# Dilated attention in a decoder trunk: heads worked in pairs on the halves of TensorE's array, with another order on VectorE and ScalarE

## The diff under test

Scores and outputs are made for both heads of a pair and tile in one go, with the heads alternating matmul by matmul. One pair's scores fill both PSUM pairs of banks, so the next pair's scores wait for both maxima. VectorE scales both units of a pair first and then takes both maxima of the next pair; ScalarE copies both transposed units first and then exponentiates the next two. The transposed probabilities get four buffers, two of them in the tile of the layer norm's vectors, whose third load therefore waits for the last outputs.

```diff
-        soft = sb("soft", [P, 2, 4])
+        soft = sb("soft", [P, 4, 4])
...
-        probT = view(2 * NG * SEQ).rearrange("p (b n) -> p b n", b=2)
+        probT2 = view(2 * NG * SEQ).rearrange("p (b n) -> p b n", b=2)
+        probT = [probT2[:, 0, :], probT2[:, 1, :], gb[:, 0, 0:NG * SEQ], gb[:, 1, 0:NG * SEQ]]
...
+                if n == 2:
+                    pool.wait_ge(o_ps, H // 2 * TT)
                 for v, vec in enumerate((ln_g, ln_b)):
                     pool.dma_start(gb[:, v, :], ...)
...
-            def scores(n):
-                pair, t, h = units[n]
-                r = slice(HD * h, HD * h + HD)
-                if n >= 2:
-                    pe.wait_ge(max_ok, n - 1)
+            def scores(m):
+                pair, t = units[m]
+                if m >= 1:
+                    pe.wait_ge(max_ok, 2 * m)
                 w = (t + 1) * P
-                o = banks(2 * (n % 2), 2).rearrange("p (g k) -> p g k", k=SEQ)
                 for g in range(NG):
                     c = g * (AW // P) + pair
-                    last = pe.matmul(o[:, g, 0:w], qryT[r, c, t * P:(t + 1) * P], keyT[r, c, 0:w], start=True, stop=True)
+                    for h in range(2):
+                        r = slice(HD * h, HD * h + HD)
+                        o = banks(2 * h, 2)[:, g * SEQ:g * SEQ + w]
+                        last = pe.matmul(o, qryT[r, c, t * P:(t + 1) * P], keyT[r, c, 0:w], start=True, stop=True)
                 last.then_inc(sc_ps, 1)
...
-            def outputs(n):
-                pe.wait_ge(pT_ok, n + 1)
+            def outputs(m):
+                pe.wait_ge(pT_ok, 2 * m + 2)
...
                         j = g * w + k
-                        c = g * AW + (2 * pair + h) * HD
-                        last = pe.matmul(ps[HD * h:HD * h + HD, 6 + m % 2, 0:P], val[:, k, c:c + HD],
-                                         probT[:, n % 2, j * P:(j + 1) * P], ...)
+                        for h in range(2):
+                            c = g * AW + (2 * pair + h) * HD
+                            last = pe.matmul(ps[HD * h:HD * h + HD, 6 + m % 2, 0:P], val[:, k, c:c + HD],
+                                             probT[(2 * m + h) % 4][:, j * P:(j + 1) * P], ...)
...
-            for n in range(N + 3):
-                if 2 <= n < N:
-                    scores(n)
-                if 2 <= n < N + 2:
-                    turn_probs(n - 2)
-                if n >= 3:
-                    outputs(n - 3)
+            for m in range(len(units)):
+                if m + 1 < len(units):
+                    scores(m + 1)
+                turn_probs(2 * m)
+                if m:
+                    outputs(m - 1)
+                turn_probs(2 * m + 1)
+            outputs(len(units) - 1)
...
-            for n in range(TT * H + 2):
-                if n < TT * H:
-                    exp_unit(n)
-                if n >= 2:
-                    copy_probs(n - 2)
+            for n in range(2):
+                exp_unit(n)
+            act.wait_ge(tok_ok, 4)
+            for m in range(TT * H // 2):
+                for h in range(2):
+                    copy_probs(2 * m + h)
+                for h in range(2):
+                    if m + 1 < TT * H // 2:
+                        exp_unit(2 * m + 2 + h)
...
-            for n in range(N + 4):
-                if 2 <= n < N:
-                    maximum(n)
-                if 1 <= n <= N:
-                    divide(n - 1)
-                if n >= 4 and (n - 4) % 2 == 1:
-                    keep_outputs((n - 4) // 2)
+            for m in range(H // 2 * TT):
+                for h in range(2):
+                    divide(2 * m + h)
+                for h in range(2):
+                    if m + 1 < H // 2 * TT:
+                        maximum(2 * m + 2 + h)
+                if m >= 2:
+                    keep_outputs(m - 2)
+            for m in range(H // 2 * TT - 2, H // 2 * TT):
+                keep_outputs(m)
```

More of the change, by code:

```diff
@@ L552, in _ @@
             values(0, NG - 1)
-            units = [(pair, t, h) for pair in range(H // 2) for t in range(TT) for h in range(2)]
-            def scores(n):
-                pair, t, h = units[n]
-                r = slice(HD * h, HD * h + HD)
-                if n >= 2:
-                    pe.wait_ge(max_ok, n - 1)
+            units = [(pair, t) for pair in range(H // 2) for t in range(TT)]
+            def scores(m):
+                pair, t = units[m]
+                if m >= 1:
+                    pe.wait_ge(max_ok, 2 * m)
                 w = (t + 1) * P
-                o = banks(2 * (n % 2), 2).rearrange("p (g k) -> p g k", k=SEQ)
                 for g in range(NG):
                     c = g * (AW // P) + pair
-                    last = pe.matmul(o[:, g, 0:w], qryT[r, c, t * P:(t + 1) * P], keyT[r, c, 0:w], start=True, stop=True)
+                    for h in range(2):
+                        r = slice(HD * h, HD * h + HD)
+                        o = banks(2 * h, 2)[:, g * SEQ:g * SEQ + w]
+                        last = pe.matmul(o, qryT[r, c, t * P:(t + 1) * P], keyT[r, c, 0:w], start=True, stop=True)
                 last.then_inc(sc_ps, 1)
             def turn_probs(n):
-                pair, t, h = units[n]
+                w = units[n // 2][1] + 1
                 pe.wait_ge(prob_ok, n + 1)
@@ L573, in turn_probs @@
                     pe.wait_ge(pT_ok, n)
[L574 to L578, removed]
-                last.then_inc(pT_ps, 1)
-            def outputs(n):
-                pair, t, h = units[n]
-                pe.wait_ge(pT_ok, n + 1)
-                m = n // 2
-                if h == 0 and m >= 2:
+                for m in range(NG * w):
+                    last = pe.transpose(banks(4, 2)[:, m * P:(m + 1) * P], masked[n % 4][:, m * P:(m + 1) * P], ident)
+                last.then_inc(pT_ps, 1)
+            def outputs(m):
+                pair, t = units[m]
+                pe.wait_ge(pT_ok, 2 * m + 2)
+                if m >= 2:
                     pe.wait_ge(o_ok, m - 1)
@@ L590, in outputs @@
                         j = g * w + k
-                        c = g * AW + (2 * pair + h) * HD
-                        last = pe.matmul(ps[HD * h:HD * h + HD, 6 + m % 2, 0:P], val[:, k, c:c + HD],
-                                         probT[:, n % 2, j * P:(j + 1) * P], start=(j == 0), stop=(j == NG * w - 1))
+                        for h in range(2):
+                            c = g * AW + (2 * pair + h) * HD
+                            last = pe.matmul(ps[HD * h:HD * h + HD, 6 + m % 2, 0:P], val[:, k, c:c + HD],
+                                             probT[(2 * m + h) % 4][:, j * P:(j + 1) * P], start=(j == 0),
+                                             stop=(j == NG * w - 1))
                 last.then_inc(o_ps, 1)
@@ L597, in _ @@
             scores(0)
-            scores(1)
             values(1, NG - 1)
             pe.wait_ge(v_ok, NG + 1)
-            N = len(units)
-            for n in range(N + 3):
-                if 2 <= n < N:
-                    scores(n)
-                if 2 <= n < N + 2:
-                    turn_probs(n - 2)
-                if n >= 3:
-                    outputs(n - 3)
+            N = 2 * len(units)
+            for m in range(len(units)):
[6 more added lines that the diff above has]
+            outputs(len(units) - 1)
             pe.wait_ge(o_ok, H // 2 * TT)
@@ L852, in exp_unit @@
                 act.activation(masked[n % 4][:, 0:w], masked[n % 4][:, 0:w], ACT.Exp, scale=SCALE,
-                               bias=soft[:, n % 2, 1:2], accum_out=soft[:, n % 2, 2:3]).then_inc(exp_ok, 1)
+                               bias=soft[:, n % 4, 1:2], accum_out=soft[:, n % 4, 2:3]).then_inc(exp_ok, 1)
             def copy_probs(n):
@@ L857, in copy_probs @@
                 act.wait_ge(pT_ps, n + 1)
-                if n >= 2:
-                    act.wait_ge(o_ps, n - 1)
-                act.copy(probT[:, n % 2, 0:w], banks(4, 2)[:, 0:w]).then_inc(pT_ok, 1)
-            for n in range(TT * H + 2):
-                if n < TT * H:
-                    exp_unit(n)
-                if n >= 2:
-                    copy_probs(n - 2)
+                if n >= 4:
+                    act.wait_ge(o_ps, n // 2 - 1)
+                act.copy(probT[n % 4][:, 0:w], banks(4, 2)[:, 0:w]).then_inc(pT_ok, 1)
+            for n in range(2):
[7 more added lines that the diff above has]
+                        exp_unit(2 * m + 2 + h)
             round_piece(expert_w, 0)
@@ L1107, in maximum @@
                 w = (t + 1) * P
-                dve.wait_ge(sc_ps, n + 1)
+                dve.wait_ge(sc_ps, n // 2 + 1)
                 if n >= 4:
@@ L1114, in maximum @@
                 chain.link(dve.tensor_tensor_reduce(out=dst, in0=src, in1=m, scale=1.0, scalar=-3.0e38,
-                                                    op0=ALU.add, op1=ALU.max, accum_out=soft[:, n % 2, 0:1]))
```

(10 more changed lines are left out.)

## What the kernel has to compute

```python
ATT_GROUPS = ((128, 1), (512, 4), (2048, 16))   # window, dilation
HEAD_DIM, HEADS_PER_GROUP = 64, 8
# for each group g and head h, over the keys of its dilated window:
s = q @ k.T * HEAD_DIM ** -0.5
s = where(band_mask, s, -inf)
lse = logsumexp(s); o = softmax(s) @ v
# the three groups are merged by softmax over their lse:
w = softmax(stack(lses)); o = sum_g w[g] * o[g]
mix = o @ w_o
```

## Baseline

| | before |
|---|---|
| time, median of 3 (range) | 1535.49 us (1533.68 to 1538.57) |
| profiled execution: time / span | 1540.25 us / 1538.5 us |
| granted clock, mean | 0.983 |
| PE, DVE, ACT busy in the span | 97%, 75%, 60% |
| attention, first scores of the loop to last outputs | 421.3 to 475.8 us |
| narrow unit: exponential / sum read / scaling / copy, mean | 0.617 / 0.186 / 0.420 / 0.458 us |
| reciprocal, mean | 0.153 us |

### Profiler output for the unedited kernel

The page is one execution under the profiler, slowest core; times in us unless marked ns, Lnnn a source line. Parts: engine busy times, 40 slices in busy tenths (PEclk is TensorE's granted clock), DMA queues, the critical chain, the costliest instruction groups (busy, mean ns, idle before and its releaser), DMA issues.

```text
span 1538.5 us, 18865 instructions
## 1 busy us (share of the span) xinstructions
PE 1485.3 (97%) x7912; PEld 1259.8 (82%) x7912; DVE 1160.8 (75%) x861; ACT 923.9 (60%) x689; POOL 7.0 (0%) x16
## 2 busy tenths in 40 slices
PE   8999999999999999999999999999999999999994
PEld 7979999989877788788788878878878878887883
DVE  4576444664455788888888898888888888988885
ACT  4444333353445477677677667767767776767771
POOL 0000000000000000000000000000000000000000
PEclk9999999999989899999999999999999999999997
DMA  9645555545501699999899989989999989998980
GB/s 323 234 144 192 191 173 190 183 164 192 191 0 56 230 356 383 318 354 377 320 352 381 371 302 364 375 317 360 370 328 351 377 326 352 357 376 315 351 326 29
DMA packets 207139, 432.75 MB, mean 281 GB/s; under 512 B 6796, under 2 KB 54372, under 8 KB 207060
## 3 DMA queue, kind: packets, MB, share of 16 engines
q1 hardware_dynamic: 205764, 427.04, 77.9%
q0 software_dynamic: 1296, 4.62, 0.9%
HBM read 430.58 MB, written 1.05 MB: 281 GB/s over the span
## 4 chain that ended last, share of the span: by engine, by line
PE 91%; DVE 5%; ACT 1%; issue 1%; DMA 0%; DVEq 0%; SPq 0%; ACTq 0%
PE ps L407 28%; PE ps L409 27%; PE ps L408 27%; PE ps L637 2%; PE ps L665 2%; DVE wl L942 1%; PE ps L566 1%; PE ps L592 1%; DVE chl L1246 1%; PE ps L578 1%; PE ps L645 1%; PE ps L646 1%; DMA raw<-in_a_w_in_dram 0%; ACT chh L901 0%; DVE arena L1039 0%
## 5 line engine op out<-in xcount | busy, mean ns | idle before, releaser
L942 DVE TENSOR_TENSOR wl<-raw,wh 128x2048 fp32r<-128x2048 f32 x357 | 814.8, 2290 | 242.3 <-ACT wh L745 241.2
L745 ACT CAST wh<-raw 128x2048 fp32r<-128x2048 f32 x357 | 682.2, 1914 | 337.8 <-PE ps L409 334.8
L407 PE MATMUL ps<-wh,parts 128*128 128x512 f32 x1480 | 584.9, 395 | 15.0 <-DVE wl L942 11.8
L409 PE MATMUL ps<-wh,parts 128*128 128x512 f32 x1480 | 576.8, 390 | 0.0
L408 PE MATMUL ps<-wl,parts 128*128 128x512 f32 x1480 | 576.0, 389 | 0.0
L407 PEld LDWEIGHTS ps<-wh,parts 128*128 128x128 f32 x1480 | 278.0, 188 | 77.7 <-DVE wl L942 15.6
L409 PEld LDWEIGHTS ps<-wh,parts 128*128 128x128 f32 x1480 | 277.8, 188 | 59.0
L408 PEld LDWEIGHTS ps<-wl,parts 128*128 128x128 f32 x1480 | 278.2, 188 | 54.5
L407 PE MATMUL ps<-chh,wh 128*128 128x256 f32 x736 | 209.4, 285 | 5.5 <-DVE wl L942 4.4
L408 PE MATMUL ps<-chl,wh 128*128 128x256 f32 x736 | 208.8, 284 | 0.0
L409 PE MATMUL ps<-chh,wl 128*128 128x256 f32 x736 | 208.8, 284 | 0.0
(11 more groups left out here) (140 smaller groups left out, 662.4 us busy)
## 6 DMA issues: line engine op xcount, KB each, us to landing
raw<-in_moe_w_gate_dram SPq DMA_DIRECT2D x104, 1024.0 KB, 7.0
raw<-in_moe_w_up_dram SPq DMA_DIRECT2D x96, 1024.0 KB, 7.1
raw<-in_moe_w_down_dram SPq DMA_DIRECT2D x88, 1024.0 KB, 6.7
arena<-in_moe_w_down_dram SPq DMA_DIRECT2D x24, 1024.0 KB, 6.6
arena<-in_moe_w_up_dram SPq DMA_DIRECT2D x16, 1024.0 KB, 7.2
raw<-in_a_w_in_dram SPq DMA_DIRECT2D x12, 1024.0 KB, 12.3
raw<-in_kv_w_dram SPq DMA_DIRECT2D x12, 1024.0 KB, 5.1
raw<-in_ffn_w_gate_dram SPq DMA_DIRECT2D x11, 1024.0 KB, 5.3
```

What stands on the lines that cost most here:

```text
L407: pe.matmul(out, sh, mh, start=start, stop=False)
L409: return pe.matmul(out, sl, mh, start=False, stop=stop)
L745: act.copy(wh[:, phase.split(k), :], phase.raw(k)).then_inc(high_ok, 1)
L942: dve.tensor_tensor(wl[:, s, :], phase.raw(k), wh[:, s, :].bitcast(F32), ALU.subtract).then_inc(low_ok, 1)
```

## Expected

TensorE was taken to bound the attention at 12.44 us a head pair; a new loop of 10.5 us would save about 8 us over four pairs, cut to 6 for weight loads, giving 1529.5 us, range 1523 to 1541.

## Timing with the edit

Change in run time: -0.55%.

| | before | after |
|---|---|---|
| time, median of 4 (range) | 1535.59 us (1533.68 to 1538.57) | 1527.71 us (1526.87 to 1528.50) |
| ratio, 95% interval | | 0.9945 [0.9929, 0.9961] |
| profiled execution: time / span | 1540.25 / 1538.5 us | 1528.50 / 1526.7 us |
| granted clock, mean | 0.983 | 0.986 |
| PE, DVE, ACT busy in the span | 97%, 75%, 60% | 96%, 76%, 60% |

The kernel became 7.9 us faster. The two profiled executions differ by more, 11.8 us: the profiled one of before took 1540.25 us, more than any of its four timed ones, and has a stretch at the 1.2 GHz level in the attention. The last experiment gives an execution at the usual time, without that stretch, and the comparison by stage is made with it.

What follows compares the result with a forecast made beforehand.

Steps and rivals of the forecast that it cites:

- TensorE bounds the attention before: Attention stage before: one head pair repeats every 12.44 us on the chain, nearly all of it matmul time.
- matmuls on different halves overlap: Scores and outputs: if neighbours on different row or column halves overlap, a pair's 9.1 us shrinks towards 4.6.
- a loop through ScalarE, VectorE and TensorE takes over: Attention after: TensorE stops being the bound, because both copies of a pair precede the next exponentials; 10.5 us a pair.
- The length of that loop: New attention loop: wide tile 5.8 us, narrow tile 4.7, together 10.5 us a pair against 12.44.
- The terms for the handovers and for the last copy of each tile: New loop's sum: in the wide tile's 5.8 us, last copy 0.79 and some 0.6 for handovers.
- four pairs save four times the difference of the periods: Attention: 10.5 us a pair against 12.44, so four pairs save about 8 us.
- The 8 us that the loop was said to save: Attention: about 8 us saved over four pairs by the new loop, before any deduction.
- The forecast of 6 us: Whole kernel: weight loads that don't overlap would leave about half the gain, so 6 us is taken off.
- the gain would stay behind the attention: After the attention: what follows is bound by TensorE too, so the gain should stay.
- The normalisation vectors that are loaded late: Late load of the normalisation vectors: claimed to have some 15 us of slack.
- the change without any overlap would lose 2 us: Attention loop with 2.9 us of wide outputs and 3.0 us waiting for scores: 12.9 us a pair, 2 us lost.
- The way to slower that was named: Attention: TensorE idles, clock stays at 1.2 GHz, about 13.9 us a pair, kernel 1541 us; chance of slower 0.20.

Runs made afterwards that it cites:

- The last experiment: The kernel before, with no edit, profiled once more: 1535.77 us (median of 8), its profiled execution 1536.17 us.

## Afterwards

### Why the prediction came out right, and which of its steps did not

The main cause of the 7.9 us: the output matmuls of the two heads lie on different column halves of TensorE's array, and issued in turn they run side by side. Outputs of a wide tile took 2 x 1.45 us before and 1.46 us after, for both heads; their records start 7 ns apart, then 102, where they stood 109 ns apart. With the heads worked one after the other and all else as in the change, the kernel took 1533.7 us; with the outputs alone alternating it took 1527.0. The overlap needs the new order of the other engines beside it: put into the old order, the alternating outputs made the kernel slower than before, 1541.8 us.

- That TensorE bounds the attention before was right in the main: a head pair (two query tiles, two heads) repeats every 12.44 us, TensorE waits 0.6 us in it, and in an execution with the clock at 2.4 GHz TensorE was busy 9.4 to 10.0 of 10 us from 432 to 462 us.
- That matmuls on different halves overlap was right, for row halves and for column halves: 12 wide score records in 1.57 us against 2 x 1.49. The Trainium skill ("TensorE: Matmul & The Clock Gate", "The mechanism") states the same for tiles at different places of the array and gives about 4 ns between their starts; this trace shows 7 for both kinds of halves.
- That a loop through ScalarE, VectorE and TensorE takes over was right. The chain after goes exponential, scaling, transposes, outputs or copy, transposes. With the outputs alternating and the scores made head by head, wide scores took 2.10 us instead of 1.57 and the period stayed at 9.68 us.
- The length of that loop was mis-sized: 5.8 us for the wide tile and 4.7 for the narrow one, measured 5.36 and 4.32, so that the period is 9.68 us, not 10.5. The terms for the handovers and for the last copy of each tile were too long; the next exponential starts while that copy still stands in the timeline (at 440.78 us, where a copy of 0.80 began at 440.09).
- That four pairs save four times the difference of the periods failed. By the measured periods it would be 4 x 2.76 = 11.0 us, and 7.7 came in. Before, four periods make 49.8 us and the attention lasted 48.9; after, they make 38.7 and it lasted 41.2. The new loop fills and drains with TensorE waiting, and in the last pair, behind a wait of 2.35 us with no more scores to make, six transposes took 1.29 us against 0.89, at a granted clock of 0.83.
- The 8 us that the loop was said to save, and the 7.9 measured, agree by luck: the period was 0.8 us a pair shorter than forecast, which is 3.3 us in four pairs, and the fill and drain that weren't counted cost the same 3.3 us. The forecast of 6 us came from a deduction for weight loads that might not overlap, and none was due: the loads of 24 wide output records took 1.3 us of busy time with the heads alternating and 2.2 with the heads one after the other.
- That the gain would stay behind the attention was right within 1 us: attention and whole span both became 7.7 us shorter, with 1.0 us more behind the attention. The normalisation vectors that are loaded late were no hindrance: the load starts at 463.75 us, they are first used at 481.42, and nothing waits for them.
- That the change without any overlap would lose 2 us was wrong, as far as it can be run: with the heads one after the other the period was 10.65 us, not 12.9, and the kernel took 1.6 us less than before. This is no test without overlap, since a part of it stays in that order. The sum took a short row of six or twelve records twice for one of twelve or 24. Each short row holds a change of operation: the first record of outputs stands 203 ns behind the transposes and the next 160, then 109 each. The Trainium skill ("TensorEngine Tiling (Array Packing)", "Key Properties") says that changing the tiling mode drains TensorE, which agrees with these 203 ns. And the second head's first records start beside the first head's last. Together 24 wide output records took 2.38 us where 2.9 had been counted.
- The way to slower that was named, the clock at its 1.2 GHz level because TensorE idles and a kernel of 1541 us, did not happen in the change but did in two kernels close to it. In the changed kernel TensorE was busy 7.5 of 10 us and the granted clock stayed 1.00 up to the last pair. With VectorE's old order put back (the next pair's maxima ahead of this pair's scaling) TensorE was busy 5.2 to 7.3 of 10 us from 432 to 472 us, the clock was 0.81 to 0.88, and the kernel took 1549.2 us. With the old order on all engines and only the outputs paired and alternating it took 1541.8 us, most executions at a mean clock of 0.976 to 0.980 against 0.986 before. Which engine's order matters most in that second case wasn't tried. The 13.9 us a pair given for this way is also too little by its own terms: doubling the four rows of transposes and the wide outputs adds 4.2 us to 10.5, so 14.7. With VectorE's old order, at the lower clock, 24 output records took 2.85 us against 1.46 and six transposes 1.54 against 0.89.

### What to carry to other kernels

Where matmuls use half of the array's rows or columns, pair them so that neighbours lie on different halves, and begin with the group that lies on the dependent chain: here the outputs' alternation cut the period from 10.65 to 9.68 us, and the scores' left it as it was in both cases. Then TensorE waits, so put first on every other engine what the chain needs next, here the scaling before the next maxima; the same overlap with the maxima first was 21.5 us worse, and 13.9 us slower than the kernel before. Read the cost of a group from a row as long as the one that it will be in, and count the fill and drain of a loop that repeats only four times.

### What the runs showed of the hardware that was not expected

- Halves overlap without strict alternation, in part: with the 12 output records of one head followed by the 12 of the other, about three of the second head ran beside the last ones of the first (starts 53 to 57 ns apart), and 24 took 2.38 us instead of 24 x 0.109 = 2.62.
- A change from 128-wide transposes to outputs or scores cost about 0.1 us at the border and 50 ns or more on the record behind it (203 and 160 ns where 109 is usual). Before, a head pair had 12 groups of scores, transposes and outputs, after it 8. An estimate from the outputs' two starts, about 0.145 us a group (203 and 160 ns less 109 each), makes that 1.7 and 1.2 us.
- One kernel's executions can differ by 10 us with the granted clock: in the old order with paired outputs, where TensorE waits 1.4 us a pair and 2.3 in the last one, one execution took 1534.1 us at a mean clock of 0.985 and the others 1540.2 to 1544.5 at 0.980 to 0.976.
- The granted clock at the start of the attention is not fixed by the kernel: the kernel before had 0.60 in one profiled execution and 1.00 in another over the same ten microseconds.
